# A feed-forward block in two stages through DRAM, with seven block products in place of eight

### What is the reference?

```python
x = x + mix @ w_out
u = dwconv_centred(rms_norm(x, norm2_w) @ w_ffn_up, ffn_conv_w, ffn_conv_b)   # width 3, along the tokens
gate, up = u[..., :D_FF], u[..., D_FF:]                                       # D_FF = 2816
return x + (jax.nn.silu(gate) * up) @ w_ffn_down
```

### What does the change do?

`ffn` becomes two functions. `ffn_up` makes gate and up of all 22 tiles and stores the hidden layer to DRAM (`act_t`); then `ffn_down` loads it and multiplies by `w_down`. For the 1024 prompt tokens both products are split into 2 x 2 blocks (tokens in halves, the inner dimension in halves, the output columns in halves) and are made by Strassen's scheme in Winograd's form: seven block products P1 to P7 of sums and differences of blocks, which are summed to the four blocks of the result. The sample's 256 tokens are multiplied as before. In `ffn_up` the two column halves are gate and up of a tile; the sums of token blocks are made once, those of weight blocks in every tile. In `ffn_down` there are 99 steps of 12 matmuls, each with operands that are loaded, summed and split for it. `out_projection` now keeps the turned tokens in float32 in the place of x1, and stores x1 to DRAM. The loops over tiles are written out in place of loops with a register.

```diff
-def out_projection(nc, w_out, first, mix_t, x_dram, x1, norm_wt, ident_dram, h_hi, h_lo):
+def out_projection(nc, w_out, first, mix_t, x_dram, x1_prompt, x1_sample, x1_dram, norm_wt, ident_dram, h_hi, h_lo):
...
         @block.sync
...
+            for t in range(NT):
+                sp.wait_ge(added, NT + t + 1)
+                if t > 0:
+                    sp.wait_ge(x1_stored, 16 * t)
+                sp.dma_start(x1_dram[t * P:(t + 1) * P, :], x1_tile(t)).then_inc(x1_stored, 16)
...
             def turned(t):
 
                 dve.wait_ge(transposed, t + 1)
-                v.tensor_tensor(xt[:, :, :], xt[:, :, :],
+                dve.wait_ge(x1_stored, 16 * t + 16)
+                v.tensor_tensor(turned_tile(t), xt[:, :, :],
                                 bc(wt[:, :].unsqueeze(2), [P, KC, P]), ALU.mult).then_inc(scaled, 1)
...
-def ffn(nc, hi, lo, w_up, w_down, conv_w, conv_b, y, out):
+def ffn_up(nc, hi, lo, turned, w_up, conv_w, conv_b, act_t):
...
         @block.sync
...
+            def load(i):
+                sp.wait_ge(t_split, i)
+                for g in range(2):
+                    sp.dma_start(raw[:, :, g], w_v[:, :, g, i * P:(i + 1) * P]).then_inc(raw_loaded, 16)
+            def store(i):
+                sp.wait_ge(acted, i + 1)
+                sp.dma_start(act_t[i], gate[:, MID]).then_inc(stored, 16)
...
         @block.scalar
...
+            copy_p1(0)
+            weight_sums_high(0)
+            copy_sample_gate(0)
+            for n, name in enumerate(("S2", "S3", "S1", "S4")):
+                token_sums_high(n, name)
+                if n == 0:
+                    copy_sample_up(0)
+            copy_u2(0)
+            copy_u3(0)
+            weights_high(1)
+            weight_sums_high(1)
+            silu(0)
+            for i in range(1, NF):
+                copy_p1(i)
+                copy_u2(i)
+                if i + 1 < NF:
+                    weights_high(i + 1)
+                copy_sample_gate(i)
+                copy_u3(i)
+                if i + 1 < NF:
+                    weight_sums_high(i + 1)
+                silu(i)
+                copy_sample_up(i)
...
         @block.vector
...
+            def weight_sums(i):
+
+                w11, w12, w21, w22 = raw[:, 0:HALF, 0], raw[:, 0:HALF, 1], raw[:, HALF:KC, 0], raw[:, HALF:KC, 1]
+                dve.wait_ge(b_split, i + 2)
+                v.tensor_tensor(w11, w12, w11, ALU.subtract).then_inc(t_summed, 1)
+                v.tensor_tensor(w12, w22, w12, ALU.subtract).then_inc(t_summed, 1)
+                dve.wait_ge(t_summed, 4 * i + 1)
+                v.tensor_tensor(w22, w22, w11, ALU.subtract).then_inc(t_summed, 1)
+                dve.wait_ge(t_summed, 4 * i + 3)
+                v.tensor_tensor(w21, w21, w22, ALU.subtract).then_inc(t_summed, 1)
...
+            def finish(i):
+                up_a(i)
+                for k in range(3):
+                    conv_up(i, k)
+                multiply(i)
...
+            weight_sums(0)
+            token_sum(0)
+            weight_sums_low(0)
+            for n in range(1, 4):
+                token_sum(n)
+            gate_a(0)
+            for n, name in enumerate(("S2", "S3", "S1", "S4")):
+                token_sum_low(n, name)
+            dve.wait_ge(const_loaded, 32)
+            gate_b(0)
+            up_b(0)
+            weights_low(1)
+            weight_sums(1)
+            for k in range(3):
+                conv_gate(0, k)
+            weight_sums_low(1)
+            for i in range(1, NF):
+                finish(i - 1)
+                gate_a(i)
+                if i + 1 < NF:
+                    weights_low(i + 1)
+                    weight_sums(i + 1)
+                gate_b(i)
+                conv_gate(i, 0)
+                conv_gate(i, 1)
+                up_b(i)
+                conv_gate(i, 2)
+                if i + 1 < NF:
+                    weight_sums_low(i + 1)
+            finish(NF - 1)
...
         @block.tensor
...
+            def multiply(name, out, i, weights, tokens, start):
+                for k in range(HALF):
+                    for r, (w, x) in enumerate(TERMS):
+                        m = nc.tensor.matmul(out, weights_of(weights, w, i, k), tokens_of(tokens, x, k),
+                                             start=(start and k == 0 and r == 0), stop=(k == HALF - 1 and r == 2),
+                                             skip_group_check=not start)
+                m.then_inc(product[name], 1)
...
+            p1(0)
+            p2(0)
+            sample_gate(0)
+            p4(0)
+            sample_up(0)
+            p6(0)
+            p7(0)
+            p5(0)
+            p3(0)
+            for i in range(1, NF):
+                p1(i)
+                p2(i)
+                p6(i)
+                sample_gate(i)
+                p7(i)
+                p4(i)
+                p5(i)
+                sample_up(i)
+                p3(i)
+
+def ffn_down(nc, act_t, w_down, x1_dram, out):
+    RAWS, RING = 4, 3
+    ORDER = (("P1", HF), ("S", NF), ("P5", HF), ("P6", HF), ("P2", HF), ("P7", HF), ("P3", HF), ("P4", HF))
...
+        def additions(n):
+
+            name, k = steps[n]
+            r, w1, w2 = raw[:, n % RAWS], wd[:, k % HF], wd[:, HF + k % HF]
+            left, right = slice(0, PW), slice(PW, D)
+            if name == "S":
+                return [(w1[:, left], w1[:, right], w1[:, left], ALU.subtract)] if k >= HF else []
+            return {"P1": [], "P5": [(sums[:, k], r[:, 0], r[:, 1], ALU.add)],
+                    "P6": [(sums[:, k], sums[:, k], r[:, 0], ALU.subtract),
+                           (w1[:, left], w2[:, right], w1[:, left], ALU.subtract)],
+                    "P2": [(w1[:, right], w2[:, right], w1[:, right], ALU.subtract)],
+                    "P7": [(r[:, 0], r[:, 0], r[:, 1], ALU.subtract)],
+                    "P3": [(r[:, 0], r[:, 0], sums[:, k], ALU.subtract)],
+                    "P4": [(w1[:, left], w2[:, left], w1[:, left], ALU.subtract)]}[name]
...
+        @block.sync
+        def _(sp):
+            def load(n):
+                if n >= RAWS:
+                    sp.wait_ge(lo_done, n - RAWS + 1)
+                for dst, src in loads(n):
+                    sp.dma_start(dst, src).then_inc(loaded[n % RAWS], 16)
...
+        @block.scalar
...
+            def high(n):
+                act.wait_ge(loaded[n % RAWS], loaded_after(n))
+                if additions_until(n):
+                    act.wait_ge(added, additions_until(n))
+                if n >= RING:
+                    act.wait_ge(*multiplied_after(n - RING))
+                for dst, src in zip(split_places(c_hi, n), operands(n)):
+                    a.activation(dst, src, ACT.Copy).then_inc(hi_done, 1)
...
+        @block.vector
...
+            add(0)
+            for n in range(N):
+                if n + 1 < N:
+                    add(n + 1)
+                low(n)
+                for name, e in last_step.items():
+                    if n == e + 2 and name != "P5":
+                        take(name)
+                    if n == e + 4 and name == "P6":
+                        residual(p5, "P7", p5_x1, "P6")
+                    if n == e + 6 and name == "P6":
+                        residual(u2p5, "P3", u2p5_x1, "P6")
...
+        @block.tensor
...
+            def step(n):
+                name, k = steps[n]
+                bank = x_ps if name in ("P1", "P6", "P7", "P4") else y_ps
+                first, last = k == 0, n == last_step[name]
+                pe.wait_ge(lo_done, n + 1)
+                c = (c_hi[:, n % RING], c_lo[:, n % RING])
+                for t in range(4):
+                    if first and FREED_BY[name] is not None:
+                        pe.wait_ge(taken[FREED_BY[name]], t + 1)
...
+                    for r, (x, w) in enumerate(TERMS):
+                        m = nc.tensor.matmul(bank[:, t], c[x][:, rows], c[w][:, cols],
+                                             start=(name in START and first and r == 0), stop=(last and r == 2),
+                                             skip_group_check=name not in START)
...
```

More of the change, by code:

```diff
@@ L1937, in out_projection, with x1_tile, turned_tile @@
         h_hi_done, h_lo_done = b.sem("wo_hhi"), b.sem("wo_hlo")
+        x1_stored = b.sem("wo_x1st")
         block = b.block()
+        def x1_tile(t):
+            if not isinstance(t, int):
+                return x1_prompt[:, ds(t, 1), :]
+            return x1_prompt[:, t:t + 1, :] if t < TP else x1_sample[:, t - TP:t - TP + 1, :]
+        def turned_tile(t):
+            return x1_tile(t).rearrange("p o (k n) -> p (o k) n", n=P)
         def second_part(engine, body):
@@ L2154, in _ @@
             turn(NT - 1)
-def ffn(nc, hi, lo, w_up, w_down, conv_w, conv_b, y, out):
+def ffn_up(nc, hi, lo, turned, w_up, conv_w, conv_b, act_t):
+    GAP = SEQ + 1
     PAD = TOK + 3
-    GAP = SEQ + 1
+    HALF = KC // 2
+    TA, TB, TSM = slice(0, PW), slice(PW, 2 * PW), slice(SEQ, TOK)
```

(291 more changed lines are left out.)

322 lines of the change are left out of this document (219 added, 103 removed).

### Where does the old version spend its time?

One profiled execution on the slowest core, in us unless ns is written; L12 is line 12 of the kernel. 1 busy time (PEld: TensorE's weight loads), 2 busy tenths in 40 slices (PEclk: granted clock), 3 DMA queues, 4 the chain that ended last, 5 costly groups with the idle time before them and its releaser, 6 DMA issues. The chain is left out here.

```text
span 2164.3 us, 29762 instructions
## 1 busy us (share of the span) xinstructions
PE 2037.8 (94%) x10642; PEld 1739.0 (80%) x10642; DVE 1366.9 (63%) x1936; ACT 607.4 (28%) x1172; POOL 226.6 (10%) x242
## 2 busy tenths in 40 slices
PE   4999999998787999898999799999999999999997
PEld 3887888887777999777888588888888888888885
DVE  6664687555765888682325457667657757766766
ACT  5111122112765666540013221211211211211120
POOL 2000485510331101000000000000000000000000
PEclk7999999999777999899999899999999999999998
DMA  5323233224552112245211211201111111021102
GB/s 176 107 88 113 87 103 110 97 91 146 168 175 85 48 51 80 81 141 191 68 37 42 69 48 30 58 29 29 56 32 29 38 49 29 29 58 29 29 10 97
DMA packets 111042, 164.12 MB, mean 76 GB/s; under 512 B 8656, under 2 KB 68080, under 8 KB 109680
## 3 DMA queue, kind: packets, MB, share of 16 engines
q1 hardware_dynamic: 81712, 119.64, 17.6%
q10 hardware_dynamic: 29248, 43.41, 5.7%
HBM read 125.45 MB, written 37.57 MB: 75 GB/s over the span
## 5 line engine op out<-in xcount | busy, mean ns | idle before, releaser
L2387 PE MATMUL ff_proj<-h_hi,ff_uhi 128*128 128x512 f32 (+1 forms) x1056 | 374.9, 355 | 10.4 <-DVE ff_ulo L2300 10.4
L2387 PE MATMUL ff_proj<-h_lo,ff_uhi 128*128 128x512 f32 (+1 forms) x1056 | 374.7, 355 | 0.0
L2387 PE MATMUL ff_proj<-h_hi,ff_ulo 128*128 128x512 f32 (+1 forms) x1056 | 374.4, 355 | 0.0
L2346 DVE TENSOR_TENSOR x<-x,ff_proj 128x512 f32<-128x512 f32 x264 | 181.4, 687 | 185.4 <-PE ff_proj L2407 183.0
L2387 PEld LDWEIGHTS ff_proj<-h_hi,ff_uhi 128*128 128x128 f32 x1056 | 200.3, 190 | 39.7 <-DVE ff_ulo L2300 10.8
L2387 PEld LDWEIGHTS ff_proj<-h_lo,ff_uhi 128*128 128x128 f32 x1056 | 200.3, 190 | 28.6
L2387 PEld LDWEIGHTS ff_proj<-h_hi,ff_ulo 128*128 128x128 f32 x1056 | 200.1, 189 | 28.0
L656 PE MATMUL pj_bank<-pj_whi,act_hi 128*128 128x512 f32 x400 | 159.6, 399 | 0.0
L656 PE MATMUL pj_bank<-pj_whi,act_lo 128*128 128x512 f32 x400 | 156.0, 390 | 0.0
L656 PE MATMUL pj_bank<-pj_wlo,act_hi 128*128 128x512 f32 x400 | 155.7, 389 | 0.0
L2258 ACT ACTIVATE ff_padded<-ff_proj 128x1024 f32<-128x1024 f32 x44 | 45.2, 1028 | 350.7 <-PE ff_proj L2387 350.7
(11 more groups left out here) (269 smaller groups left out, 4206.1 us busy)
## 6 DMA issues: line engine op xcount, KB each, us to landing
ff_rawu<-w_up SPq DMA_DIRECT2D x44, 512.0 KB, 4.9
pj_raw<-w_in SPq DMA_DIRECT2D x28, 512.0 KB, 3.7
ff_rawd<-w_down SPq DMA_DIRECT2D x22, 512.0 KB, 3.6
sf_rows<-scratch_acs_rows SPq DMA_DIRECT2D x10, 1024.0 KB, 7.8
wo_raw<-w_out SPq DMA_DIRECT2D x16, 512.0 KB, 3.7
scratch_proj<-hd_pieces ACTq DMA_DIRECT2D x30, 256.0 KB, 2.0
n_x<-tokens SPq DMA_DIRECT2D x14, 512.0 KB, 4.3
hd_pieces<-scratch_xbc_tiles SPq DMA_DIRECT2D x10, 512.0 KB, 4.5
```

The costliest lines, as they stand in the source:

```text
L2346: nc.vector.tensor_tensor(v, v, ring(g), ALU.add).then_inc(added, 1)
L2387: m = nc.tensor.matmul(proj[:, g, t0:t0 + n], U[w][:, s, k, g], X[x][:, k, t0:t0 + n], start=(k == 0 and r == 0), stop=(k == KC - 1 and r ...
```

### How fast was the old version?

| What | Value |
|---|---|
| time, median of 3 | 2162.61 us (2162.03 to 2163.28) |
| span of the profiled execution | 2164.3 us |
| TensorE matmuls | 2037.8 us busy, 94% of the span, 10642 matmuls |
| VectorE | 1366.9 us busy, 63% |
| ScalarE | 607.4 us busy, 28% |
| feed-forward part (`ffn`) | from about 1230 us to the end |
| TensorE idle ahead of its first matmul | 10.4 us, ended by the split of the first weights |
| TensorE idle ahead of the last tile's down products | 9.2 us, ended by the split of the last hidden tile |
| load of 512 KB of `w_up` / `w_down` | 4.9 / 3.6 us from issue to landing |
| DMA traffic | 164.12 MB, 76 GB/s over the span |

### What happened to the run time?

Faster: a run takes 3.4% less time than it did.

The changed kernel takes 2086.54 us (median, 2085.67 to 2091.0) against 2162.32 us: a ratio of 0.9656, 95% interval 0.9638 to 0.9673, or 75.8 us saved. The forecast was 2098 us, with a range of 2080 to 2124.

The account below looks back on a forecast made before the run. TensorE was taken to bound the feed-forward part, its matmuls starting without a gap. 91 us of matmuls removed, less 38 us added, plus 12 us returned, made 65 us saved: 2098 us, range 2080 to 2124.

Parts of the forecast that it names:

- 91 us of matmuls: Feed-forward part, both stages: fewer matmuls on TensorE take 91 us off the path; before, 22 tiles take 913 us.
- 38 us of new waits: Feed-forward part, added time: first tile 11 us, gap between the stages 20 us, clock 3 us, some waits 4 us.
- 12 us returned: End of the old feed-forward part: the last tile's wait goes, 9 us with 3 us of clock.
- First stage: Up projection: 84 wide and 48 narrow matmuls a tile, 24.8 us in place of 27.54; 22 tiles are 546 us.
- Second stage: Down products: 99 steps of 12 wide matmuls, 276 us; before, 60 a tile at 0.233 us, 13.95 us a tile.
- First tile: Start of first stage: token block sums by VectorE, with ScalarE's copies, come later than TensorE wants, about 11 us.
- Gap between the stages: TensorE runs dry through addition, taps, product, store, first load and split: about 20 us, plus 3 us for the clock.
- Other waits: Feed-forward part: some further waits of TensorE, place not named, about 4 us.
- The strongest way to the other side: First stage: VectorE and ScalarE chain doesn't close in 24.8 us; 4 us wait per tile, 88 us, 2186 us; slower 0.06.

### Why was the prediction right?

The kernel went from 2162.32 to 2086.54 us. The main cause of these 75.8 us is that TensorE, which had no idle time in the steady state, has fewer matmuls to run. With the first stage put back to eight block products, but still in two stages through DRAM, the kernel took 2134.69 us, a ratio of 0.9864; with both stages put back it took 2164.07 us, 1.0005 (0.999 to 1.002) of the kernel before. So the first stage's seven products gave 45 us, the second's 30 us, and the rebuilding by itself nothing that can be measured: by the traces its new cost (a gap between the stages, 16.2 us and 2.2 us of slow clock) and its gains (12 us for a wait ahead of the last tile that is gone, about 7 us for a slightly faster matmul in the second stage) cancel.

The forecast of 65 us saved was the sum of 91 us of matmuls, 38 us of new waits and 12 us returned. The traces have 92, 29 and 12 us, which makes 75. Point by point:

- *First stage, 24.8 us a tile of 128 features, with 84 wide matmuls for 96.* It was 25.04 us, where the up projection took 27.54: 55 us saved in 22 tiles and not 60. Four of the seven products read a token sum whose low part lies in SBUF in four runs of 128 columns; such a product took 2.77 us for 12 matmuls, in place of 2.72, and four of them make 0.2 us of the 0.24 by which the tile was longer than forecast. That the layout is the reason is not shown; no run changed it. The Trainium skill, "SBUF — State Buffer", section "Specifications (TRN2)", gives lines of 16 bytes, of which full bandwidth needs at least two hits per line, and says that each crossing to a new line pays a penalty. Four runs of 128 float32 values cross as many such lines as one run of 512, so this rule alone doesn't account for the 2%, and no run here tests it.
- *Second stage, 99 steps of 12 matmuls, 276 us.* It was 269.7 us and 2 us for the clock: 0.2267 us a matmul and not the 0.233 us taken over from the down products of the kernel before. 37 us saved and not 31. What made the old down products slower stays open: halving VectorE's additions to x1 in the kernel before left its tile (up projection and down products) at 41.49 us, and letting the prompt's stationary slices begin at multiples of 128 gave 41.43 us, a fifth of what was to be explained at most. The Trainium skill, "TensorE: Matmul & The Clock Gate", section "Back-to-back issue gap", gives for 512 columns an isolated gap of about 216 ns at the full clock, and about 131 ns a matmul in a sustained stream of weight loads and matmuls. The traces here don't agree with the second figure: in the kernels before and after, long stretches of such pairs ran at 0.2267 us a matmul, and none faster.
- *First tile, 11 us, for sums of token blocks that come late.* It was 8.6 us of waits in the first two tiles, and about 2 us of slow clock behind the longest of them: right in size. 4.5 us of it are a wait for a token sum; 2.6 us are a wait for the split weight sums of the second tile, which VectorE, still at the work of the first, made late, and which the forecast didn't name. The kernel with eight products in the first stage has none of these waits.
- *Gap between the stages, from the last tile's VectorE work through the store and the first load to the first split, 20 us and 3 us of clock.* It was 16.2 us and 2.2 us. The links were the ones named. VectorE's work took 7.2 us and the split 2.0, which leaves about 11 of the 20 us for store, change of stage and first load; they took 7.0 us.
- *Other waits, 4 us.* There were none: from the third tile on TensorE waited for nothing but the gap between the stages.
- *Returned, 12 us for the old wait ahead of the last tile's down products and its clock.* Right: the kernel before shows 9.2 us and 3 us of clock there.

So the mechanism and the sign were right, and the time of 2086.54 us lies 11 us below the forecast of 2098: the gap (4 us), the clock behind it (1 us) and the other waits (4 us) were set too high, while 6 us too little saved in the second stage and 5 us too much in the first nearly cancel, which is luck.

The strongest way to the other side, a kernel of 2186 us, was that VectorE and ScalarE, in order and with a single buffer for raw weights, would not close their chain in a tile's 25 us, with 4 us of waiting in every tile. It did close: VectorE was busy for 19.84 us of a tile of 25.04, which the estimate of 20 us had, and each of its waits in the steady state (2.9 us for the high part of the weights, for one) ended before TensorE needed the result.

### What carries over to other kernels?

Where TensorE is busy without a gap, an algorithm with fewer block products pays by the count of matmuls, as long as the extra sums and splits fit on VectorE in the shorter period: count VectorE's work against the new period of the tile (here 19.84 of 25.04 us), and not against the old. A split into two stages cost one gap here, from the last product of the first stage through the store and the load to the first split of the second, 16 us and 2 us of clock; it was made up by waits that the one-stage form had at its end and by the faster matmul. The data didn't ask for the whole gap: the first step of the second stage reads the first hidden tile, whose store was issued at 1277.08 us, over 500 us earlier, but `ffn_up` ends by waiting for all 22 stores before `ffn_down` loads anything. No run let the loads start earlier. When two engines run at exactly the same pace, the trace doesn't tell which one leads. Halving the work of the suspected one can tell: here VectorE's additions fell from 687 to 421 ns and TensorE's tile stayed at 41.49 us, so they did not lead.

### What did the runs show of the hardware?

The clock around three waits of TensorE, stretches of the changed kernel (busy us by engine, then the granted clock, DMA share, GB/s):

```profile
1240.00:1250.00 10.00, 5.53 (x26) 4.58 (x25) 8.62 (x5) 7.58 (x5) 0.00 (x0) 0.72 0.03 7
1260.00:1270.00 10.00, 7.44 (x33) 5.78 (x31) 9.86 (x10) 4.97 (x4) 0.00 (x0) 1.00 0.00 0
1270.00:1280.00 10.00, 9.98 (x55) 8.69 (x56) 9.59 (x7) 3.38 (x4) 0.00 (x0) 1.00 0.55 172
1800.00:1810.00 10.00, 3.11 (x7) 2.48 (x8) 3.06 (x5) 3.44 (x6) 0.00 (x0) 0.50 0.76 244
1810.00:1820.00 10.00, 10.00 (x43) 8.20 (x42) 4.38 (x8) 3.48 (x7) 0.00 (x0) 0.95 1.04 394
```

In the first stretch TensorE had waited 4.5 us, and its next matmuls began 0.43 us apart, as at 1.2 GHz. In the second it waited 2.6 us, and in the third, right behind that wait, it went on at 2.4 GHz, a granted clock of 1.00. Behind the gap of 16.2 us (the last two stretches) the first nine matmuls ran at 1.2 GHz, a granted clock of 0.50, and 2 us were lost. It was also not expected that the same 128 x 128 by 512 matmul has two paces at a granted clock of 1.00 in two parts of one kernel, with no wait on record in either: in the kernel before, 0.227 us in the up projection and 0.2325 us in the down products.
